# Eight-core RetNet/SWA decoder step: the retention calendar with one sample sequence a step, five of them in the gaps of the feed-forward, and the last four norm transposes behind other products

## The chip, the cores and the metric

One Trainium2 chip; the same program runs on 8 cores at once, each on its own data (one prompt of 2048 tokens and 16 sample sequences of 4 tokens). The metric is the device time of the slowest core in microseconds, as the median of several executions. The kernel before takes 2043.82 us.

## The reference, cut to what matters

Two layers, each a mixer and a SwiGLU feed-forward. The first mixer is retention with 4 heads (key 256, value 512); the second is sliding-window attention and is not touched. For a prompt the retention runs in 16 chunks of 128 tokens; for a sample it is one chunk of 4 tokens that starts from a stored state:

```
scores = einsum('bihd,bjhd->bhij', q, k) * decay
o = einsum('bhij,bjhe->bihe', scores, v)
o = o + einsum('bihd,bhde->bihe', q_dec, S)
S_new = exp(C * lg) * S + einsum('bjhd,bjhe->bhde', k_dec, v)
...
o = rms_norm(o)                                  # per head
y = (silu(g) * o) @ w_out
x = x + y;   x = x + swiglu(rms_norm(x, norm_ffn), ...)
```

Each core so has 16 samples x 4 heads = 64 sample states of 256 x 512 in float32 (512 KB), which are read from HBM, used, updated and written back, and 4 heads x 16 chunks = 64 chunks of the prompt.

## The kernel before, in words

Every engine runs one list of instructions written out by hand; semaphores join them. The retention stage is a loop of 64 **steps** k (head k // 16, chunk k % 16) in `pe_ret`, `act_ret`, `dve_ret`, `pool_ret`; SP issues the loads and stores of the sample states in `sp_ret`. In a step TensorE (PE) does, in this order: the scores (L585), the gate and value products of the next chunk (L502), a sample sequence, the transposes of the next key chunk (L511) and of the last gated output (L519), the key-value product (L692), perhaps a norm's transposes (L449), the output products (L705, L709), the product with `w_ret_out` of a chunk before (L534), and in two of four steps a slice of the q or k projection (L479). A step with a slice is called a long step here, one without a short step. The sum of L534's result into X is DVE's at L1016, in PSUM banks 0 and 1.

**A sample sequence** m is a chain over four engines: SP loads state m into one of three buffers (L1118), but only when state m-3 has been written back and the update of m-2 has been made; ScalarE (ACT) copies it to bfloat16 in a single buffer (`act_state`, L733), which waits for the products of m-1; PE makes its two pairs of products (`pe_state`, L601 and L605); DVE updates the state (`dve_s0`, L979); SP stores it. The products write banks 0 and 1, which L534 also uses. Bank 7 gathers the sample outputs of a head from its first to its last sequence.

**The calendar.** `SFIRST` and `SLAST` say in which steps a head's 16 sequences lie. Head 0 has steps 6 to 20, head 1 21 to 36, head 2 37 to 48, head 3 49 to 64, where step 64 stands for the first gap of the feed-forward. Where a head has fewer steps than 16, `_sample_plan` puts two sequences in some: step 13 of head 0, and steps 39, 41, 44 and 46 of head 2. These are doubled steps; the second sequence comes after the key-value product. The samples' own projections and sums hang on the calendar: `pe_sqk` (L479 in its 64-column form) two steps ahead of a head's first, `pe_svg` (L558) at the end of the step before it, `pe_sotr` (L616) and `pe_sy` (L626) two and three steps behind the last.

**The norm tiles.** Tiles 4 to 16 of the first norm are made in steps 0 to 9 (`NORMS`): ACT squares (L422), POOL takes the root, ACT scales (`act_ncp`, L439), PE transposes (`pe_nt`, L449), DVE writes them with the gain (`dve_ht`, L459). In steps 6 to 9 the transposes of a tile stand between the key-value and the output products of the same step in which the tile is scaled.

**The feed-forward** of layer 0 runs in units (L1175: 16 products of 512 columns for one of 22 blocks of 128 columns and one of 5 token slices; ACT silu L1183, DVE product L1198). After each unit comes a **gap**, in which leftovers of the retention are placed (`pe_ret_gap` and its like), and from gap 4 on one output product of 1024 columns (L1218), whose banks alternate between 4, 5 and 6, 7 (`out_bank`), drained by DVE (L1231). A unit's two banks alternate too, so unit n+2 waits for the product of unit n.

Of the kernel before, what the change touches and what calls it, by code (L numbers as in the profile page):

```python
# [88 lines left out]
SFIRST, SLAST = (6, 21, 37, 49), (20, 36, 48, 64)  # L89
SQK = {f - 2: h for h, f in enumerate(SFIRST)}  # L90
NORMS = {0: (NT,), 1: (4,), 2: (5, 6), 3: (7,), 4: (8, 9), 5: (10, 11), 6: (12,), 7: (13,), 8: (14,), 9: (15,)}

def _sample_plan():
    at = {}
    for h in range(RH):
        f, n = SFIRST[h], SLAST[h] - SFIRST[h] + 1
        twice = [f + (i + 1) * n // (NB - n + 1) for i in range(NB - n)]
        s = 0
        for k in range(f, f + n):
            for _ in range(2 if k in twice else 1):  # L100
# [101 lines left out]
class Mega:  # L202
# [433 lines left out]
    def pe_ret(self, q):  # L636
# [9 lines left out]
        for k in range(NK):  # L646
# [5 lines left out]
            ms = SAMPLES.get(k, [])  # L652
# [6 lines left out]
            if ms and not late:  # L659
                self.pe_state(q, ms[0], 0)  # L660
            if k + 1 < NK:
                self.pe_tokens(q, "v", k + 1, 4)
            if ms and late:
                self.pe_state(q, ms[0], 0)
# [9 lines left out]
            if k + 1 in SFIRST:  # L674
                self.pe_sktr(q, SFIRST.index(k + 1), bt)
# [7 lines left out]
            elif k + 1 in SFIRST:  # L683
                self.freed[bt] = ("act_sktok", 3 * SFIRST.index(k + 1) + 3)
            elif k + 1 < NK and k != 3:
                self.freed[bt] = ("act_ktok", k + 2)
# [123 lines left out]
    def act_ret(self, q):  # L810
# [8 lines left out]
        for k in range(NK):  # L819
            h, c = divmod(k, NT)  # L820
            ms = SAMPLES.get(k, [])
# [34 lines left out]
            for m in SAMPLES.get(k + 1, [])[:1]:  # L856
                self.act_state(q, m)
# [32 lines left out]
    def load_rope(self, q, s):  # L890
# [6 lines left out]
             31: ("ro2",), 32: ("rq3",), 33: ("rk3",), 39: ("rv3",), 43: ("rg3",), 47: ("ro3",), 48: ("fg0_0",), 53: ("fu0_0",), 59: ("fo0_0",)}  # L897
# [1163 lines left out]
```

## Time and profile before

| | us |
|---|---|
| median of 3 runs | 2043.82 (2041.67 to 2045.0) |
| the profiled execution | 2046.97 |
| its span, core 4, the slowest | 2045.3 |
| spans of cores 0 to 7 | 2042.7, 2037.0, 2024.3, 2037.8, 2045.3, 2038.7, 2036.0, 2044.4 |
| granted TensorE clock, mean by core | 0.978 to 0.986 |

A span goes from the first to the last instruction of a core; the profiled execution lies 1.7 us above its span. The retention stage fills the first 750 us of core 4. Times of rows are microseconds from the start of that core's span; the number behind the start is how long the group of instructions is busy, xN is how many they are, and the bracket is the idle time of the engine before them and what ended it.

### The profile page before, as it was taken

To read this page: it belongs to the slowest core of one execution; us is meant where nothing else is said; L and a number is where in the kernel's file an instruction comes from. 1 tells how busy PE (TensorE), PEld (TensorE's weight loads), DVE (VectorE), ACT (ScalarE), POOL (GpSimd) and SP (SyncE) were. 2 spreads that over 40 slices of the span, in tenths; PEclk is the share of its full clock that TensorE was granted. 3 is DMA by queue.
4 is the path that set the end of the run, shared out by engine and by line. 5 is a ranking of instruction groups with operands and counts; after the bars stand their busy time and mean duration, and the time that the engine had idled before them with its cause. 6 is when DMAs were issued, how large, how long until landed. Compare 5 with 4: busy or idle time off the path is not lost.

```text
span 2045.3 us, 30979 instructions; the slowest of 8 cores (2024.3 to 2045.3 us)
## 1 busy us (share of the span) xinstructions
PE 1864.5 (91%) x10646; PEld 867.1 (42%) x10850; DVE 1027.7 (50%) x1528; ACT 734.3 (36%) x1201; POOL 345.0 (17%) x543
## 2 busy tenths in 40 slices
PE   5789899998889999999999996899888999999998
PEld 2333344433334444444444443444443444444444
DVE  2456556655556673333433446566662434333444
ACT  3555444554445671111111145566665111111110
POOL 3322222221223320000000013223230000000000
PEclk9999999999999999999999998999998899999999
DMA  8535744655554371453114201200023330330104
GB/s 157 147 58 127 174 104 124 143 138 144 145 155 108 100 171 26 52 104 62 20 28 67 34 9 23 40 1 1 1 40 52 62 62 1 63 48 15 32 9 162
DMA packets 103831, 153.87 MB, mean 75 GB/s; under 512 B 6464, under 2 KB 56640, under 8 KB 103616
## 3 DMA queue, kind: packets, MB, share of 16 engines
q0 software_dynamic: 59920, 59.91, 20.5%
q1 hardware_dynamic: 42672, 89.87, 13.8%
q8 instruction: 91, 1.49, 0.3%
q10 hardware_dynamic: 1088, 2.10, 0.3%
q14 instruction: 60, 0.49, 0.1%
HBM read 167.08 MB, written 48.76 MB: 106 GB/s over the span
## 4 chain that ended last, share of the span: by engine, by line
PE 77%; issue 7%; DVE 7%; DMA 4%; ACT 4%; POOL 1%; DVEq 0%; ACTq 0%; another core or an unknown queue 0%; SPq 0%; POOLq 0%
PE PS L1175 30%; PE PS L1218 14%; PE PS L502 10%; PE PS L479 5%; PE PS L534 3%; PE PS L1407 3%; PE PS L1474 3%; DMA R<-w_ret_in 2%; PE PS L1395 1%; DVE R L979 1%; DMA R<-state 1%; DVE R L1658 1%; DVE R L459 1%; PE PS L601 1%; PE PS L605 1%
## 5 line engine op out<-in xcount | busy, mean ns | idle before, releaser
L1175 PE MATMUL PS<-R 128*128 128x512 bf16 (+1 forms) x3463 | 660.1, 343 | 4.2 <-issue 0.8
L1175 PEld LDWEIGHTS PS<-R 128*128 128x128 bf16 x3520 | 301.9, 98 | 347.1 <-issue 12.5
L1183 ACT ACTIVATE R<-PS 128x512 bf16<-128x512 f32 (+1 forms) x220 | 114.9, 522 | 764.3 <-PE PS L1175 764.2
L1218 PE MATMUL PS<-R 128*128 128x512 bf16 x1362 | 330.6, 382 | 16.6 <-DVE R L459 6.7
L1198 DVE TENSOR_TENSOR R<-R,PS 128x512 bf16<-128x512 bf16 (+1 forms) x220 | 130.4, 593 | 419.7 <-PE PS L1175 385.3
L1231 DVE TENSOR_TENSOR R<-R,PS 128x1024 f32<-128x1024 f32 x192 | 234.5, 1221 | 158.5 <-PE PS L1218 156.5
L502 PE MATMUL PS<-R 128*128 128x512 bf16 x1008 | 242.1, 386 | 4.6 <-DVE R L967 1.8
L1218 PEld LDWEIGHTS PS<-R 128*128 128x128 bf16 x1408 | 134.7, 98 | 171.2 <-issue 21.9
L979 DVE SCALAR_TENSOR_TENSOR R<-R,PS 128x1024 f32<-128x1024 f32 x64 | 78.2, 1221 | 133.2 <-PE PS L605 133.2
L502 PEld LDWEIGHTS PS<-R 128*128 128x128 bf16 x1024 | 94.6, 99 | 118.2 <-issue 28.6
L479 PE MATMUL PS<-R 128*128 128x512 bf16 (+1 forms) x621 | 122.8, 348 | 18.7 <-DVE R L1016 9.2
L534 PE MATMUL PS<-R 128*128 128x512 bf16 x492 | 123.8, 390 | 10.5 <-DVE R L979 4.7
L405 POOL DMA_DIRECT2D R<-w_ffn_in x24 | 21.9, 914 | 465.3 <-PE PS L1175 461.8
L1007 DVE SCALAR_TENSOR_TENSOR R<-R,PS 128x1024 f32<-128x1024 f32 x60 | 72.9, 1215 | 51.2 <-PE PS L692 51.2
L459 DVE TENSOR_TENSOR R<-PS,R 128x1024 bf16<-128x1024 bf16 (+1 forms) x68 | 80.1, 1186 | 33.1 <-PE PS L449 18.1
L738 ACT ACTIVATE R<-PS 128x512 bf16<-128x512 f32 x64 | 38.1, 595 | 161.1 <-PE PS L502 160.7
L1016 DVE TENSOR_TENSOR R<-R,PS 128x512 f32<-128x512 f32 x128 | 84.9, 678 | 18.6 <-PE PS L534 17.7
L479 PEld LDWEIGHTS PS<-R 128*128 128x128 bf16 x640 | 53.3, 99 | 88.2 <-issue 37.4
L449 PE MATMUL PS<-R 128*128 128x128 bf16 (+1 forms) x544 | 43.8, 228 | 49.5 <-ACT R L439 43.5
L439 ACT ACTIVATE R<-R 128x1024 bf16<-128x1024 f32 (+1 forms) x68 | 77.7, 1147 | 26.8 <-POOL R L433 26.7
L534 PEld LDWEIGHTS PS<-R 128*128 128x128 bf16 x512 | 48.2, 100 | 84.0 <-issue 37.4
L864 POOL TENSOR_SCALAR R<-R 128x1 f32<-128x1 f32 x64 | 26.3, 411 | 325.4 <-ACT R L802 325.4
(162 smaller groups left out, 2016.0 us busy)
## 6 DMA issues: line engine op xcount, KB each, us to landing
R<-state SPq DMA_DIRECT2D x64, 512.0 KB, 5.1
ss_out<-R SPq DMA_DIRECT2D x64, 512.0 KB, 3.5
R<-w_ffn_in POOLq DMA_DIRECT2D x16, 1024.0 KB, 11.3
R<-xp SPq DMA_DIRECT2D x16, 512.0 KB, 7.4
R<-w_ret_in POOLq DMA_DIRECT2D x8, 1024.0 KB, 14.4
R<-w_ffn_out POOLq DMA_DIRECT2D x8, 1024.0 KB, 10.8
yp<-R SPq DMA_DIRECT2D x16, 512.0 KB, 2.6
R<-w_ffn_in POOLq DMA_DIRECT2D x8, 768.0 KB, 8.6
```

The source lines that it names most:

```text
L439: q.e.activation(out=self.hb[j % 2][0:n, :], in_=self.X[0:n, t, :], func=AF.Copy, scale=self.nst[0:n, j % 2, 1:2]).then_inc(self.S["act_nc ...
L459: q.e.tensor_tensor(out=self.HT[:, :, t * 128:t * 128 + n], in0=self.psb(self.bank["nt", j])[:, :, 0:n], in1=self.gainT[:, gi, :].unsqueez ...
L479: ins = q.e.matmul(dst, lhsT=w[:, dc, oc * 128:(oc + 1) * 128], rhs=self.HT[:, dc, tok0:tok0 + n], start=dc == 0, stop=dc == 7)
L502: ins = q.e.matmul(self.ps(b), lhsT=self.HT[:, dc, c * 128:(c + 1) * 128], rhs=self.W[name][:, dc, :], start=dc == 0, stop=dc == 7)
L534: ins = q.e.matmul(self.ps(b + hf), lhsT=self.out_in(k)[:, ec, :], rhs=self.W[name][:, ec, hf * 512:(hf + 1) * 512], start=ec == 0, stop=e ...
L979: q.e.scalar_tensor_tensor(out=v, in0=v, scalar=g4[m // NB], in1=self.ps2(b), op0=ALU.mult, op1=ALU.add).then_inc(self.S["dve_s0"], 1)
L1016: q.e.tensor_tensor(out=xv, in0=xv, in1=self.ps(b + hf), op=ALU.add).then_inc(self.S["dve_x"], 1)
L1175: ins = q.e.matmul(self.ps(bb)[:, 0:n], lhsT=w[:, dc, u * 128:(u + 1) * 128], rhs=self.HT[:, dc, tok0:tok0 + n], start=dc == 0, stop=dc == 7)
L1183: q.e.activation(out=self.sgl[i % 2][:, 0:n], in_=self.ps(self.bank["unit", i])[:, 0:n], func=AF.Silu).then_inc(self.S["act_fs"], 1)
L1198: q.e.tensor_tensor(out=self.aT[k % 2][:, u, 0:n], in0=self.sgl[i % 2][:, 0:n], in1=self.ps(self.bank["unit", i] + 1)[:, 0:n], op=ALU.mult ...
L1218: ins = q.e.matmul(self.ps(b + hf), lhsT=a[:, u, tt * 128:(tt + 1) * 128], rhs=w[:, u, hf * 512:(hf + 1) * 512], start=u == 0, stop=u == G ...
L1231: q.e.tensor_tensor(out=xv, in0=xv, in1=self.ps2(b), op=ALU.add).then_inc(self.S["dve_fx"], 1)
```

## The change

The calendar becomes one sequence a step: head 0 in steps 5 to 20, head 1 in 21 to 36, head 2 in 37 to 52, head 3 in 53 to 68, where 64 to 68 are gaps 0 to 4 of the feed-forward. No step is doubled. The samples' projections and sums move with it: for head 0 two steps (`pe_sqk`) or one step (`pe_svg`) earlier, for head 3 four steps later; head 3's last sum goes from gaps 3 and 4 to gaps 8 and 9, and the tile of the sample tokens in the second norm from gap 6 to gap 12. The transposes of tiles 12, 13 and 14 stand one step later than their scaling, those of tile 15 at the end of step 9, behind a product with `w_ret_out` and ahead of the slice that reads them. Two weight loads are issued later (`rv3` in step 40 for 39, `fu0_0` in 56 for 53).

```diff
-SFIRST, SLAST = (6, 21, 37, 49), (20, 36, 48, 64)
-SQK = {f - 2: h for h, f in enumerate(SFIRST)}
+SFIRST, SLAST = (5, 21, 37, 53), (20, 36, 52, 68)
+SQK = {(2, 19, 35, 51)[h]: h for h in range(RH)}
+SKT = {(3, 20, 36, 52)[h]: h for h in range(RH)}
+SGAP = {g: 64 + g for g in range(5)}
...
-def _sample_plan():
...
+SAMPLES = {SFIRST[h] + i: NB * h + i for h in range(RH) for i in range(NB)}
...
@@ pe_ret
-            for m in ms[1:]:
-                self.pe_state(q, m, 0)
             if h == RH - 1 and c >= 3:
                 self.pe_nt(q, 1, c - 3, 4)
-            if k > 5:
-                for t in NORMS.get(k, ()):
-                    self.pe_nt(q, 0, t, 4)
+            if 7 <= k <= 9:
+                self.pe_nt(q, 0, k + 5, 4)
...
             if k <= 5:
                 for i, t in enumerate(NORMS.get(k, ())):
-                    self.pe_nt(q, 0, t, (7, 0)[i])
+                    self.pe_nt(q, 0, t, (7 if k < 5 else 4, 0)[i])
+            if k == 9:
+                self.pe_nt(q, 0, 15, 4)
...
@@ dve_ret
             self.dve_gated(q, k)
+            if k == 9:
+                self.dve_ht(q, 0, 15)
...
@@ pe_ret_gap
-            self.pe_state(q, NK - 1, 4)
-        elif gap == 1:
+        if gap in SGAP:
+            self.pe_state(q, SAMPLES[SGAP[gap]], 4)
+        if gap == 1:
             self.pe_y(q, NK - 1, 4)
-        elif gap == 2:
-            self.pe_nt(q, 1, 13, 6)
-        elif gap == 3:
-            self.pe_nt(q, 1, 14, 6)
+        elif gap in (2, 3, 4):
+            self.pe_nt(q, 1, 11 + gap, 6)
+        elif gap == 8:
             self.claim(q, 7)
             self.pe_sotr(q, RH - 1, 7)
-        elif gap == 4:
-            self.pe_nt(q, 1, 15, 6)
+        elif gap == 9:
             self.pe_sy(q, RH - 1, 7)
-        elif gap == 6:
-            self.pe_nt(q, 1, NT, 6)
+        elif gap == 12:
+            self.pe_nt(q, 1, NT, self.out_bank())
...
@@ act_ret_gap
+        elif gap == 4:
+            self.act_tas(q, RH - 1)
...
+        if gap in SGAP and SGAP[gap] < SLAST[3]:
+            self.act_state(q, SAMPLES[SGAP[gap] + 1])
```

PE in step 41 before, from its key-value product (L692) to its slice (L479): the rows L601 and L605 are a sample sequence.

```order
468 L519 MATMUL PS<-R 128x128 x4
469 L692 MATMUL PS<-R 128x512 x2
470 L601 MATMUL PS<-R 64x512 x2
471 L605 MATMUL PS<-R 128x512 x2
472 L705 MATMUL PS<-R 128x512
473 L709 MATMUL PS<-R 128x512 x2
474 L534 MATMUL PS<-R 128x512 x8
475 L479 MATMUL PS<-R 128x512 x16
```

The same place after the change (L507, L680, L690, L694, L522 and L467 are the lines of the transposes, the key-value, output, `w_ret_out` and slice products there).

```order
466 L507 MATMUL PS<-R 128x128 x4
467 L680 MATMUL PS<-R 128x512 x2
468 L690 MATMUL PS<-R 128x512
469 L694 MATMUL PS<-R 128x512 x2
470 L522 MATMUL PS<-R 128x512 x8
471 L467 MATMUL PS<-R 128x512 x16
```

The second sequence is gone from between the key-value and the output products; the first, behind the gate or the value product, stays.

PE in the feed-forward before, from unit 1 (the first L1175 here) to the first output product (L1218) in gap 4: L449 are norm transposes, L616 and L626 the last sum of head 3.

```order
740 L1175 MATMUL PS<-R 128x512 x16
741 L534 MATMUL PS<-R 128x512 x8
742 L1175 MATMUL PS<-R 128x512 x16
743 L449 MATMUL PS<-R 128x128 x8
744 L1175 MATMUL PS<-R 128x512 x16
745 L449 MATMUL PS<-R 128x128 x8
746 L616 MATMUL PS<-R 128x64 x4
747 L1175 MATMUL PS<-R 128x512 x16
748 L449 MATMUL PS<-R 128x128 x8
749 L626 MATMUL PS<-R 64x512 x8
750 L1218 MATMUL PS<-R 128x512 x8
```

The same after the change, from unit 1 (L1157) into gap 3; L589 and L593 are a sample sequence, L522 the last product with `w_ret_out`, L437 norm transposes.

```order
732 L1157 MATMUL PS<-R 128x512 x16
733 L589 MATMUL PS<-R 64x512 x2
734 L593 MATMUL PS<-R 128x512 x2
735 L522 MATMUL PS<-R 128x512 x8
736 L1157 MATMUL PS<-R 128x512 x16
737 L589 MATMUL PS<-R 64x512 x2
738 L593 MATMUL PS<-R 128x512 x2
739 L437 MATMUL PS<-R 128x128 x8
740 L1157 MATMUL PS<-R 128x512 x16
741 L589 MATMUL PS<-R 64x512 x2
742 L593 MATMUL PS<-R 128x512 x2
743 L437 MATMUL PS<-R 128x128 x8
```

Gaps 1 to 3, and gap 4 in the same way, get a sequence each, ahead of what stood there; L616 and L626 have left gaps 3 and 4.

DVE in step 9 before: the tile's write (L459) is between the chunk state (L1007) and the sums into X (L1016); L1027 is the gated output.

```order
96 L1007 SCALAR_TENSOR_TENSOR R<-R,PS 128x1024
97 L459 TENSOR_TENSOR R<-PS,R 128x8x128
98 L993 COPY R<-R 128x2x4
99 L994 TENSOR_TENSOR R<-R 64x256
100 L1016 TENSOR_TENSOR R<-R,PS 128x512 x2
101 L1027 SCALAR_TENSOR_TENSOR R<-PS,R 128x512
```

After the change step 9 writes two tiles (L447): tile 14 where tile 15 stood, and tile 15 behind the gated output (L1011).

```order
99 L991 SCALAR_TENSOR_TENSOR R<-R,PS 128x1024
100 L447 TENSOR_TENSOR R<-PS,R 128x8x128
101 L977 COPY R<-R 128x2x4
102 L978 TENSOR_TENSOR R<-R 64x256
103 L1000 TENSOR_TENSOR R<-R,PS 128x512 x2
104 L1011 SCALAR_TENSOR_TENSOR R<-PS,R 128x512
105 L447 TENSOR_TENSOR R<-PS,R 128x8x128
```

So the last tile that the slice of step 9 needs is written last in that step.

## Rows read from the trace of the kernel before

**Rows 1.** The page, busy time by engine, core 4.
```profile
PE 1864.5 (91%) x10646; PEld 867.1 (42%) x10850; DVE 1027.7 (50%) x1528; ACT 734.3 (36%) x1201; POOL 345.0 (17%) x543
```

**Rows 2.** What PE waited for, core 4, 500 to 600 us; sum, times, longest.
```profile
PE PS L601 <- ACT R L733: 12.1, 4, 4.9
```

**Rows 3.** Timeline of PE, core 4: L558 ahead of heads 2 and 3, steps 41 to 44.
```profile
452.19 1.92 PE L558 MATMUL PS<-R 128*64 128x512 bf16 x16 [1.78 <-DVE R L1016]
...
509.01 0.64 PE L601 MATMUL PS<-R 128*64 128x512 bf16 x2 [4.86 <-ACT R L733]
...
518.17 0.28 PE L585 MATMUL PS<-R 128*128 128x128 bf16 x2
...
529.75 0.28 PE L585 MATMUL PS<-R 128*128 128x128 bf16 x2
...
537.47 0.28 PE L585 MATMUL PS<-R 128*128 128x128 bf16 x2
...
600.82 1.92 PE L558 MATMUL PS<-R 128*64 128x512 bf16 x16 [1.79 <-DVE R L1016]
```

**Rows 4.** Timelines of SP and ACT, core 4: a state's load and its copy.
```profile
495.86 0.75 SPq L1118 DMA_DIRECT2D R<-state  x1
...
507.81 1.06 ACT L733 ACTIVATE R<-R 128x1024 bf16<-128x1024 f32 x1 [2.88 <-DMA R<-state]
```

**Rows 5.** The page, DMA issues, KB each, median us to landing.
```profile
R<-state SPq DMA_DIRECT2D x64, 512.0 KB, 5.1
```

**Rows 6.** Core 7: its span, and L558 ahead of heads 2 and 3 (PE timeline).
```profile
core 7: 2044.4 us, clock 0.978
...
454.52 1.92 PE L558 MATMUL PS<-R 128*64 128x512 bf16 x16 [1.79 <-DVE R L1016]
...
597.86 1.92 PE L558 MATMUL PS<-R 128*64 128x512 bf16 x16 [1.79 <-DVE R L1016]
```

**Rows 7.** Timeline of PE, core 4: starts of steps 13 and 14, L558 ahead of 21.
```profile
199.23 0.28 PE L585 MATMUL PS<-R 128*128 128x128 bf16 x2
...
214.05 0.28 PE L585 MATMUL PS<-R 128*128 128x128 bf16 x2
...
288.76 1.49 PE L558 MATMUL PS<-R 128*64 128x512 bf16 x12 [1.70 <-DVE R L1016]
```

**Rows 8.** Timeline of PE, core 4: steps 8 and 9, and the start of 10.
```profile
148.29 0.28 PE L585 MATMUL PS<-R 128*128 128x128 bf16 x2
...
155.62 0.61 PE L449 MATMUL PS<-R 128*128 128x128 bf16 x8 [2.07 <-ACT R L439]
...
158.44 0.28 PE L585 MATMUL PS<-R 128*128 128x128 bf16 x2
...
172.29 0.28 PE L585 MATMUL PS<-R 128*128 128x128 bf16 x2
```

**Rows 9.** Timeline of PE, core 4: starts of steps 51 and 52.
```profile
636.80 0.29 PE L585 MATMUL PS<-R 128*128 128x128 bf16 x2
...
644.96 0.28 PE L585 MATMUL PS<-R 128*128 128x128 bf16 x2
```

**Rows 10.** Timeline of all engines, core 4: the gaps of the first feed-forward.
```profile
754.65 1.22 DVE L979 SCALAR_TENSOR_TENSOR R<-R,PS 128x1024 f32<-128x1024 f32 x1 [0.26 <-PE PS L605]
...
757.75 1.15 ACT L439 ACTIVATE R<-R 128x1024 bf16<-128x1024 f32 x1 [1.20 <-POOL R L433]
...
759.60 3.62 PE L1175 MATMUL PS<-R 128*128 128x512 bf16 x15
...
763.50 3.62 PE L1175 MATMUL PS<-R 128*128 128x512 bf16 x16
...
774.72 1.89 PE L1218 MATMUL PS<-R 128*128 128x512 bf16 x8 [1.95 <-DVE R L1021]
...
786.78 1.89 PE L1218 MATMUL PS<-R 128*128 128x512 bf16 x8 [1.21 <-DVE R L459]
```

**Rows 11.** DMA issues of core 4, 740 to 800 us.
```profile
R<-w_ffn_in POOLq DMA_DIRECT2D x2, 1024.0 KB, 14.9
```

More of the change, by code:

```diff
@@ L651, in pe_ret @@
             c0 = cc * 128
-            ms = SAMPLES.get(k, [])
+            m = SAMPLES.get(k)
             late = bool(slices(k - 1)) or k in SFIRST
@@ L658, in pe_ret @@
                 self.pe_tokens(q, "g", k + 1, bg)
-            if ms and not late:
-                self.pe_state(q, ms[0], 0)
+            if m is not None and not late:
+                self.pe_state(q, m, 0)
             if k + 1 < NK:
                 self.pe_tokens(q, "v", k + 1, 4)
-            if ms and late:
-                self.pe_state(q, ms[0], 0)
+            if m is not None and late:
+                self.pe_state(q, m, 0)
             if k == 4:
@@ L673, in pe_ret @@
                 self.pe_ktr(q, k + 1, bt)
-            if k + 1 in SFIRST:
-                self.pe_sktr(q, SFIRST.index(k + 1), bt)
+            if k in SKT:
+                self.pe_sktr(q, SKT[k], bt)
             if k - 2 in SLAST:
@@ L682, in pe_ret @@
                 self.freed[bt] = ("act_sotg", SLAST.index(k - 2) + 1)
-            elif k + 1 in SFIRST:
-                self.freed[bt] = ("act_sktok", 3 * SFIRST.index(k + 1) + 3)
+            elif k in SKT:
+                self.freed[bt] = ("act_sktok", 3 * SKT[k] + 3)
             elif k + 1 < NK and k != 3:
@@ L836, in act_ret @@
                 self.act_ktok(q, k + 1)
-            if k + 1 in SFIRST:
-                self.act_sktok(q, SFIRST.index(k + 1))
+            if k in SKT:
+                self.act_sktok(q, SKT[k])
             if k - 2 in SLAST:
                 self.act_sotg(q, SLAST.index(k - 2))
-            for m in ms[1:]:
-                self.act_state(q, m)
             for t in NORMS.get(k, ()):
@@ L855, in act_ret @@
                 self.act_ssqr(q, SLAST.index(k))
-            for m in SAMPLES.get(k + 1, [])[:1]:
-                self.act_state(q, m)
+            if k + 1 in SAMPLES:
+                self.act_state(q, SAMPLES[k + 1])
     def pool_rs(self, q, k):
@@ L1074, in dve_ret @@
                 self.dve_sstm(q, SFIRST.index(k))
-            if ms:
-                self.dve_s0(q, ms[0], g4)
+            if k in SAMPLES:
+                self.dve_s0(q, SAMPLES[k], g4)
             self.dve_sf(q, k, g128)
-            for m in ms[1:]:
-                self.dve_s0(q, m, g4)
             if h == RH - 1 and c >= 3:
                 self.dve_ht(q, 1, c - 3)
-            if k > 5:
-                for t in NORMS.get(k, ()):
-                    self.dve_ht(q, 0, t)
+            if 7 <= k <= 9:
+                self.dve_ht(q, 0, k + 5)
             if k in SLAST:
                 self.dve_osum(q, SLAST.index(k))
-            for m in SAMPLES.get(k + 1, []):
-                self.dve_pads(q, m)
+            if k + 1 in SAMPLES:
+                self.dve_pads(q, SAMPLES[k + 1])
             for kk in outs(k):
@@ L1328, in act_ret_gap @@
             self.act_otg(q, NK - 1)
-            self.act_tas(q, RH - 1)
             self.act_nsq(q, 1, 14)
             self.act_ncp(q, 1, 14)
-        elif gap == 1:
-            self.act_ssqr(q, RH - 1)
         elif gap == 2:
@@ L1336, in act_ret_gap @@
             self.act_ncp(q, 1, 15)
-        elif gap == 3:
+        elif gap == 4:
+            self.act_tas(q, RH - 1)
+        elif gap == 5:
+            self.act_ssqr(q, RH - 1)
+        elif gap == 8:
             self.act_sotg(q, RH - 1)
-        elif gap == 5:
+        elif gap == 10:
             self.act_nsq(q, 1, NT)
             self.act_ncp(q, 1, NT)
+        if gap in SGAP and SGAP[gap] < SLAST[3]:
+            self.act_state(q, SAMPLES[SGAP[gap] + 1])
     def dve_ret_gap(self, q, gap):
-        if gap == 0:
-            self.dve_s0(q, NK - 1, self.g4)
-            self.dve_osum(q, RH - 1)
-        elif gap == 1:
+        if gap in SGAP:
+            m = SAMPLES[SGAP[gap]]
+            self.dve_s0(q, m, self.g4)
+            if m + 1 < RH * NB:
+                self.dve_pads(q, m + 1)
+            else:
+                self.dve_osum(q, RH - 1)
+        if gap == 1:
             self.dve_x(q, NK - 1)
-        elif gap == 2:
+        elif gap in (2, 3, 4):
+            self.dve_ht(q, 1, 11 + gap)
+        elif gap == 7:
             self.dve_gs(q, RH - 1)
-            self.dve_ht(q, 1, 13)
-        elif gap == 3:
-            self.dve_ht(q, 1, 14)
-        elif gap == 4:
-            self.dve_ht(q, 1, 15)
+        elif gap == 9:
             self.dve_sy(q, RH - 1)
-        elif gap == 6:
+        elif gap == 12:
             self.dve_ht(q, 1, NT)
```

21 lines of the change are left out of this document (3 added, 18 removed).

## The prediction

> **What bounds the kernel now.** The page comes first: PE is busy 91% of the span [rows 1], so time can only go where PE waits or computes something it needn't. The view of what PE waited for names the largest such place in the retention: between 500 and 600 us it waits four times for ACT's copy of a sample state, 12.1 us in all and up to 4.9 us at once [rows 2]. The timeline shows where: a doubled step's second sequence stands between the key-value and the output products, and the single bfloat16 buffer lets ACT begin its copy only when the first sequence's products are done. In step 41 the copy waits further, for the state itself: its load was issued at 495.86, and the copy started at 507.81, which is 11.9 us for a transfer that takes 5.1 us in the median [rows 4, 5]. Another state load can't be issued before the update two sequences back, and in a doubled step these follow each other closely.
>
> **Head 2's stretch, the largest term.** From `pe_svg` ahead of step 37 to `pe_svg` ahead of step 49 are 12 steps, and four of them are doubled. They take 600.82 - 452.19 = 148.6 us on core 4 [rows 3] and 597.86 - 454.52 = 143.3 us on core 7 [rows 6]. What would 12 steps with one sequence take? Head 1 is such a calendar: 16 steps from 288.76 [rows 7] to 452.19 [rows 3], 163.4 us. Four steps fewer are two long ones of 11.58 (518.17 to 529.75) and two short ones of 7.72 (529.75 + 7.72 = 537.47) [rows 3], 38.6 us, which leaves 124.8. About 2 us of head 1's stretch were a wait for weights of its own, so I take 123 (122.5 to 125). The stretch so gets shorter by 25.6 us on core 4 and by 20.3 us on core 7. That holds all of it: the waits, the slow products after the longest one, and the moved products themselves. What hides the single sequence afterwards is what hides it in head 1: a whole step between two copies. If that cover were gone a short step would cost up to the 4.86 of step 41.
>
> **Step 13** is the fifth doubled one: 214.05 - 199.23 = 14.8 us [rows 7] against 11.6 for a long step, 3.2 us.
>
> **Norm tiles in steps 6 to 9.** In each the transposes wait for ACT's scaling of the same step, 2.07 us in step 8 [rows 8], and steps 6, 7 and 9 look the same. One step later the scaled tile is long there. Step 8 takes 10.15 us now [rows 8]; a short step that already has its transposes one step behind takes 644.96 - 636.80 = 8.16 [rows 9], with the same list of work for ACT. So steps 6, 7 and 8 give 2.0 each, 6.0. Step 9 is where the stall goes: tile 15 is transposed behind the product with `w_ret_out`, and DVE writes it only behind the gated output. Counted from the step's start, the output products end near 6.9 us; then come ACT's square (0.8), POOL's root (1.2 with its hand-overs), the gated output (0.7) and the write (1.2), so the slice starts at about 11.2 and ends at 14.7, estimates from the same operations elsewhere in the trace. Step 9 takes 172.29 - 158.44 = 13.85 now [rows 8], so it loses 0.85. Sum 5.2 gained (bounds 2 and 8; above since PE's products ran slowly after the wait of step 6).
>
> **Head 0 one step earlier.** The samples' q and k products go to the end of step 2, behind the write of tile 6 in the bank they need, the first sequence to step 5. The same work leaves steps 4 to 6. I count nothing, between a loss of 2 us (PE must wait for that write, and DVE's rotations delay the scores' mask) and a gain of 1 us (`pe_svg` waits for tile 8 in place of tile 9).
>
> **Gaps 0 to 4, the price.** Before, the state's products ran only in gap 0, and unit 2 started at 759.60, unit 3 at 763.50, the first output product at 774.72 [rows 10]. After:
> - Gap 1: ACT scales tile 14 until 758.9 at the latest (757.75 + 1.15), some 0.6 earlier since a copy of the samples' sum is gone from before it, then copies the state (1.06 [rows 4]) until 759.4. PE has ended unit 1 near 758.0 (759.60 less the 1.7 of the product with `w_ret_out`), so it waits 1.5. The products are 0.65. Then the product with `w_ret_out` stands in the same banks and must wait for the update: unit 1's product on DVE, then 1.22 [rows 10], to about 761.8; it ends at 763.5. Gap 1 costs 3.9 us.
> - Gap 2: the load of this state can only be issued behind the update that ends at 755.9, so at 756.4, and two weight loads are then under way that take 14.9 us each [rows 11]. At 11.9, as in step 41 [rows 4], it lands at 768.3 and is copied at 769.4; unit 2 ended at 767.0. Wait 2.4, products 0.65: 3.1 us, 7.0 in all.
> - Gap 3: the copy stands behind the squares and the scaling of tile 15 on ACT: wait 0.7, products 0.65, 8.3 in all. The weights have landed by then, so gap 4's load takes 5.1.
> - Gap 4: the first output product takes banks 6 and 7. Bank 7 is free only after the last sequence, ACT's copy of its sum and DVE's add; on DVE the update (1.22) and the add (0.7) stand ahead of the write of tile 15 (1.2). I come to 4.2 us from the unit's end to the output product against 3.55 now (which held the 1.95 wait for the samples' last sum [rows 10]). So 9.0 in all.
> - Later: the samples' sum in gaps 8 and 9 costs 1.3 of products and about 0.9 where an output product waits for bank 7; the 1.21 wait behind tile 16 [rows 10] goes, since in gap 12 the bank is the one whose turn it is. Net +1.
>
> Sum 10 us lost. Bounds: 5 if every load lands in 5.1 and no wait but the banks' is left, 18 if the three loads of gaps 2 to 4 all take 11.9 us and hold ACT's queue, where the silus of the units stand behind the copies.
>
> One rule of the Trainium skill bears on this load. Its page "DMA: Bandwidth & Descriptors", section "Queues, rings and completion order", says that each of the 16 engines takes turns between the queue rows that have work, a packet at a time. Both weight loads are in one row and the state in another, so by that rule the state gets every second turn, takes twice its free time, 10.2 us as an estimate, and gap 2 would cost 1.4 rather than 3.1. The 11.9 of step 41, under one weight load and a store, speaks for somewhat more, and I went by it.
>
> **The sum**, core by core, since the slowest sets the time. Gains beside head 2: 3.2 + 5.2 = 8.4; loss 10; net +1.6. Core 4: 2045.3 - 25.6 + 1.6 = 2021.3. Core 7: 2044.4 [rows 6] - 20.3 + 1.6 = 2025.7. The others were up to 21 us shorter than core 4 and gained less. So the slowest span falls by 19.6. The profiled execution lies 3 us above the median of the runs, so both the run and the median fall alike: 2046.97 - 19.6 = 2027.4 and 2043.82 - 19.6 = 2024.2 us. The forecast is 2024.
>
> **The rivals.**
> - *The gaps take most of it back.* All three loads are slow, ACT's line carries it from gap to gap: 8 us more, 2032. For it: the chain of load, copy, products and update over two gaps is near 9.4 us with a free DMA, more than two gaps of 3.9. Against: the two weight loads, issued near 752, end near 767 [rows 11]. Chance 0.13.
> - *The doubled steps are not the cause.* If the 4.86 wait in step 41 comes from the weight load next to it, a single sequence there waits too. Then of the 12.1 us of waits [rows 2] the 4.86 stays and half as much again beside the next weight load, some 8 us: 2032. For it: the load really was slow. Against: in head 1 weights load just as often and no wait of this kind is seen. Chance 0.08.
> - *The transposes only move their wait.* Step 9 and the head-0 shift eat the 6 us: 2029. It lies within the forecast's own range.
> - *The gaps cost almost nothing*, as PE never waits and only the 2.6 us of products are added: 2016. Against: gap 1's bank and bank 7 are certain. Chance 0.06.
> - *Slower than before.* The pauses in the gaps bring TensorE to its lower clock, and it stays there while units with pauses follow. A unit of 3.62 then takes 7.2. From 20 / 3.6, that is 6 units at 1.2 GHz, the change is no gain, and all 9 units of gaps 0 to 8 would give 2056 less what they overlap, so about 2050. For it: after the 4.86 wait the two products take 0.64, slower than products do elsewhere. Against: that step had recovered before 518.17, since the next one is a normal 11.58 [rows 3], and no pause foreseen here is longer than 3.5. The page "TensorE: Matmul & The Clock Gate" of the Trainium skill, section "Part 1: The HAM clock gate", says that an idle array is set to 1.2 GHz and that sustained work releases it; with units of 16 products between the pauses this speaks for a short penalty. Chance 0.04.
>
> **How the numbers follow.** Forecast 0.69, the rivals 0.13, 0.08, 0.06 and 0.04. The forecast's own range is 2017 to 2031: loss in the gaps 5 to 14, norm tiles 2 to 8, head 0 from -2 to +1, head 2 by core 20 to 26. With the dearer rivals up to 2033 and the cheap one from 2015 the range is 2013 to 2034. A difference within 0.2%, 4 us, is about what a measurement of this kernel can't tell from no change. Faster by more than that 0.93, within it 0.03, slower 0.04.
>
> **What would show it.** The waits for L733 in head 2's stretch gone and the stretch near 123 us on every core; steps 7 and 8 at 8.2 us; in step 9 a wait for the write of tile 15 of about 2 us ahead of the slice; in gap 1 two waits (copy, then bank), in gap 2 a wait whose ACT side waits for R<-state; the first output product 9 us later against unit 0. It would be wrong if heads 2 and 3 showed new waits: the sums of head 2 now fall in steps 52 to 55, where ACT also makes norm tiles and a short step leaves it little idle time, or if unit rows in gaps 5 to 8 were still waiting for late silus.

## The result: 0.7% faster, two thirds of what was forecast

The changed kernel takes 2031.86 us in the median; the kernel before took 2045.0 us on the same chip. The ratio is 0.9934, with a 95% interval of 0.9921 to 0.9947: 13.5 us less (10.8 to 16.2), where the forecast said 19.6. The profiled execution took 2032.88 us. In some executions of either kernel the cores of one die show a lower granted clock and the time is longer (2169.01 us in one of the changed kernel, cores 4 to 7 at 0.89 to 0.90), and every ratio leaves these out. The 2031.86 lies just above the forecast's own range, 2017 to 2031, and inside the whole one, 2013 to 2034. The numbers of this document are microseconds; experiments ran on other chips or at other times, beside their own runs of the kernel before, and are compared by their ratios.

Engines of the changed kernel on its slowest core, 6, against [rows 1], and the groups that changed their size:

```profile
PE 1886.2 (93%) x10850; PEld 869.7 (43%) x10850; DVE 1028.1 (51%) x1528; ACT 732.8 (36%) x1201; POOL 346.0 (17%) x543
...
L1200 PE MATMUL PS<-R 128*128 128x512 bf16 x1408 | 339.3, 384 | 9.9 <-DVE R L447 8.7
...
R<-state SPq DMA_DIRECT2D x64, 512.0 KB, 5.4
```

The spans of its cores show that the gain is very unlike from core to core:

```profile
core 0: 2012.5 us, clock 0.983
core 1: 2023.8 us, clock 0.980
core 2: 2028.1 us, clock 0.980
core 3: 2026.0 us, clock 0.981
core 4: 2024.4 us, clock 0.982
core 5: 2025.6 us, clock 0.980
core 6: 2031.3 us, clock 0.978
core 7: 2022.0 us, clock 0.982
```

Core 4 lost 20.9 us (forecast 24.0) and core 7 lost 22.4 (forecast 18.7). But core 6, which was at 2036.0 before, lost only 4.7 and is now the slowest.

**Where the time went, by stretch.** The starts of the steps (the rows of the scores, L585 before and L573 after) and of the units cut every core's trace into stretches. Means over the 8 cores, worked out from those rows:

| stretch | before | after | gained | forecast |
|---|---|---|---|---|
| start to step 10 (norm tiles, head 0's shift) | 171.2 | 168.5 | 2.7 | 5.2 |
| step 13 | 15.7 | 11.3 | 4.4 | 3.2 |
| L558/L546 ahead of step 37 to unit 0 | 292.6 | 274.2 | 18.4 | 20.5 |
| unit 0 to the end | 1296.5 | 1308.0 | -11.5 | -10 |
| span | 2038.3 | 2024.2 | 14.1 | 18.9 |

The 20.5 is the prediction's 123 against the mean of the old stretch, 143.5. The missing 4.8 us are in three places: 1.3 in the first two rows, 2.1 in heads 2 and 3, 1.5 in the gaps; the steps that stand in no row gained 0.1.

**The doubled steps** are gone as foreseen. Core 4, PE, step 41 and what follows it; compare [rows 3], where the sequence waited 4.86:

```profile
439.96 1.92 PE L546 MATMUL PS<-R 128*64 128x512 bf16 x16 [1.79 <-DVE R L1000]
...
482.13 0.28 PE L573 MATMUL PS<-R 128*128 128x128 bf16 x2
...
493.56 0.27 PE L573 MATMUL PS<-R 128*128 128x128 bf16 x2
...
508.86 0.41 PE L589 MATMUL PS<-R 128*64 128x512 bf16 x2
```

The step is 493.56 - 482.13 = 11.4 long, the length of a long step. Over the cores, steps 39, 41, 44, 45 and 46 (two sequences in four of them) fell by 4.5, 6.0, 4.3, 1.8 and 3.9 us, 20.4 together, and nothing else between 37 and 48 grew.

Steps 37 to 48 as a whole take 117.0 us on every core now, 26.5 less than the old mean of 143.5. Of these, 5.6 are the projections of head 3's samples, which have left steps 47 and 48; with them the stretch would be 122.6, and the prediction's working gave 123. That work, and the sums of head 2, came back in steps 50 to 55, which take 6.1 more.

**Step 49 is where something came back.** It took 11.87 on every core before and takes 13.90 in the mean now, 17.56 on core 6. What PE and DVE waited for there on core 6, by the timelines of ACT, DVE and PE:

```profile
554.46 0.38 ACTq L1109 DMA_DIRECT2D sp_out<-R  x1
...
555.68 0.86 POOL L393 DMA_DIRECT2D R<-w_ret_out  x1
...
564.70 1.22 DVE L988 COPY R<-PS 128x1024 f32<-128x1024 f32 x1 [5.52 <-DMA sp_out<-R]
...
566.02 1.06 ACT L795 ACTIVATE R<-R 128x1024 bf16<-128x1024 f32 x1 [4.30 <-DVE R L988]
566.99 1.04 ACT L720 ACTIVATE R<-R 128x1024 bf16<-128x1024 f32 x1
...
568.17 0.64 PE L589 MATMUL PS<-R 128*64 128x512 bf16 x2 [3.41 <-ACT R L720]
...
569.28 3.59 PE L490 MATMUL PS<-R 128*128 128x512 bf16 x8
```

At the boundary between two heads the running state of the prompt is stored (L1109) and DVE may only write the next head's first state (L988) once it is out. Here the store takes some 10 us, beside a load of weights, a store and loads of sample states. DVE stands 5.5 us, ACT's copy of the running state (L795) stands behind it, and the copy of a sample's state (L720) behind that; PE waits 3.41 for it, and eight products then take 3.59 in place of 1.9. On core 4 the same boundary shows the other face, a wait for the weights loaded there:

```profile
567.74 3.38 PE L522 MATMUL PS<-R 128*128 128x512 bf16 x8 [3.02 <-DMA R<-w_ret_out]
```

Both faces stand in steps 17 and 33 of the kernel before too. In step 49 they are new: steps 47 and 48 held the projections of head 3's samples before and took 21.0 us together, and take 15.4 now. The two steps ahead of steps 17 and 33 take 15.4 in both kernels, so the waits come where the stretch ahead is short. A run that only lengthens it again was not made.

**The norm tiles.** Core 4, PE, steps 7 to 9, against [rows 8]:

```profile
135.37 0.28 PE L573 MATMUL PS<-R 128*128 128x128 bf16 x2
...
143.64 0.27 PE L573 MATMUL PS<-R 128*128 128x128 bf16 x2
...
151.80 0.28 PE L573 MATMUL PS<-R 128*128 128x128 bf16 x2
...
159.95 0.61 PE L437 MATMUL PS<-R 128*128 128x128 bf16 x8
163.23 3.61 PE L467 MATMUL PS<-R 128*128 128x512 bf16 x16 [2.67 <-DVE R L447]
166.68 0.28 PE L573 MATMUL PS<-R 128*128 128x128 bf16 x2
```

Steps 7 and 8 are 8.3 and 8.2, and the wait in step 9 is the one foreseen. The slice starts 11.4 after the step's start (11.2 foreseen) and the step takes 14.88 (14.7 foreseen). But on core 6 the same slice behind the same wait reads so:

```profile
151.94 0.28 PE L573 MATMUL PS<-R 128*128 128x128 bf16 x2
...
163.37 5.30 PE L467 MATMUL PS<-R 128*128 128x512 bf16 x16 [2.67 <-DVE R L447]
168.51 0.28 PE L573 MATMUL PS<-R 128*128 128x128 bf16 x2
```

Mean over the cores 15.93. Steps 6, 7 and 8 gave 3.3, 2.9 and 2.0 rather than 2.0 each; in step 6, and on five cores in step 7, the products behind the wait had been slow as well. Head 0's shift made steps 2 and 3 longer by 3.3 and 2.2, and steps 4 and 5 shorter by 0.5 and 0.9.

**The gaps.** PE of core 6; unit 0 starts at 721.85:

```profile
730.93 0.41 PE L589 MATMUL PS<-R 128*64 128x512 bf16 x2 [1.03 <-ACT R L720]
...
733.40 1.89 PE L522 MATMUL PS<-R 128*128 128x512 bf16 x8 [1.75 <-DVE R L963]
735.12 3.62 PE L1157 MATMUL PS<-R 128*128 128x512 bf16 x16
742.37 0.64 PE L589 MATMUL PS<-R 128*64 128x512 bf16 x2 [3.63 <-ACT R L720]
...
743.48 1.03 PE L437 MATMUL PS<-R 128*128 128x128 bf16 x8
744.31 5.56 PE L1157 MATMUL PS<-R 128*128 128x512 bf16 x16
...
750.92 3.62 PE L1157 MATMUL PS<-R 128*128 128x512 bf16 x16
...
758.58 3.51 PE L1200 MATMUL PS<-R 128*128 128x512 bf16 x8 [2.84 <-DVE R L447]
```

Gap 1 has its two waits, and unit 2 starts 13.3 after unit 0 here (9.6 before, 13.5 foreseen). So it does on core 0 too. On the other six cores it starts 13.8 to 14.9 after unit 0, 14.3 in the mean of all, since the product with `w_ret_out` is slow behind the same two waits, as on core 1:

```profile
731.10 3.44 PE L522 MATMUL PS<-R 128*128 128x512 bf16 x8 [1.75 <-DVE R L963]
```

Gap 2 waits 3.63 for the copy on core 6, the longest of all; on core 1 it doesn't wait, and the mean is 1.9. The timelines of SP and ACT on core 6 say why:

```profile
728.29 0.57 SPq L1100 DMA_DIRECT2D R<-state  x1
...
741.17 1.06 ACT L720 ACTIVATE R<-R 128x1024 bf16<-128x1024 f32 x1 [9.91 <-DMA R<-state]
```

From its issue to the start of the copy the load took 12.9 us here, 10.2 to 13.9 over the cores and 12.4 in the mean; the prediction went by 11.9. By the rule of the Trainium skill that the prediction weighed ("DMA: Bandwidth & Descriptors", section "Queues, rings and completion order") it would have been 10.2, as an estimate. Core 1 shows just that, the other seven show 10.6 to 13.9, and the measurement decides.

The first output product starts 36.7 us after unit 0, in the mean over the cores 35.6 against 24.7 before, so 10.9 later; 9.0 was foreseen. PE's waits between the two grew from 2.0 to 8.5 us in the mean. The work itself takes 24.8 on core 0, where none of it is slow, and 27.1 in the mean.

The clock granted in those stretches, core 6 (columns: stretch, length, busy time of PE, PEld, DVE, ACT, POOL with their counts, granted clock as a share of 2.4 GHz, DMA share, GB/s):

```profile
735.00:740.00 5.00, 3.74 (x18) 1.48 (x16) 0.91 (x2) 0.00 (x0) 0.00 (x0) 1.00 1.06 203
742.40:746.00 3.60, 3.60 (x16) 1.64 (x17) 2.96 (x6) 1.46 (x3) 0.07 (x1) 0.50 1.09 262
746.00:749.80 3.80, 3.80 (x13) 1.39 (x11) 0.49 (x1) 2.58 (x3) 0.71 (x2) 0.71 0.90 295
750.00:755.00 5.00, 5.00 (x32) 2.21 (x30) 3.79 (x7) 1.65 (x2) 0.00 (x0) 1.00 0.28 105
758.60:761.90 3.30, 3.30 (x8) 1.15 (x9) 0.00 (x0) 0.00 (x0) 0.00 (x0) 0.50 0.10 39
```

On core 6 the clock is at its lower level, 1.2 GHz, for some 3 to 6 us behind each of the two longer waits, and back at 2.4 GHz within the unit that follows or ahead of it. The rival in which it stays low for units on end did not happen; a short penalty did, about 2 us a time. The page "TensorE: Matmul & The Clock Gate" of the Trainium skill, section "Part 1: The HAM clock gate", says that sustained work releases the clock, and the trace agrees.

### The profile page after: what moved, and what is told of

Its sections match the earlier page's. It is cut to its first block, busy times and chain, and to the rows that moved or that the text cites. A ratio compares the mean times of both kernels' runs of the same rounds, so it can differ in the third digit from the quotient of the medians.

```text
span 2031.3 us, 31185 instructions; the slowest of 8 cores (2012.5 to 2031.3 us)
## 1 busy us (share of the span) xinstructions
PE 1886.2 (93%) x10850; PEld 869.7 (43%) x10850; DVE 1028.1 (51%) x1528; ACT 732.8 (36%) x1201; POOL 346.0 (17%) x543
## 4 chain that ended last, share of the span: by engine, by line
PE 79%; DVE 7%; issue 6%; ACT 3%; DMA 3%; POOL 1%; DVEq 0%; ACTq 0%; SPq 0%; POOLq 0%
PE PS L1157 30%; PE PS L1200 15%; PE PS L490 10%; PE PS L467 6%; PE PS L1460 3%; PE PS L1393 3%; PE PS L522 3%; DMA R<-w_ret_out 1%; PE PS L1381 1%; DVE R L447 1%; DVE R L1644 1%; DVE R L963 1%; DVE R L1000 1%; PE PS L589 1%; PE PS L1422 1%
## 5 line engine op out<-in xcount | busy, mean ns | idle before, releaser
L1157 PE MATMUL PS<-R 128*128 128x512 bf16 (+1 forms) x3520 | 666.1, 344 | 0.5 <-DVE R L1688 0.5
L1157 PEld LDWEIGHTS PS<-R 128*128 128x128 bf16 x3520 | 302.6, 98 | 348.0 <-issue 13.9
L1200 PE MATMUL PS<-R 128*128 128x512 bf16 x1408 | 339.3, 384 | 9.9 <-DVE R L447 8.7
L490 PE MATMUL PS<-R 128*128 128x512 bf16 x1024 | 243.0, 384 | 2.1 <-DVE R L951 1.1
L467 PE MATMUL PS<-R 128*128 128x512 bf16 (+1 forms) x640 | 129.4, 359 | 18.9 <-DVE R L447 9.7
L522 PE MATMUL PS<-R 128*128 128x512 bf16 x512 | 122.3, 382 | 9.8 <-DMA R<-w_ret_out 4.4
L467 PEld LDWEIGHTS PS<-R 128*128 128x128 bf16 x640 | 54.7, 102 | 93.7 <-issue 45.4
L447 DVE TENSOR_TENSOR R<-PS,R 128x1024 bf16<-128x1024 bf16 (+1 forms) x68 | 80.1, 1187 | 28.6 <-PE PS L437 14.6
L1000 DVE TENSOR_TENSOR R<-R,PS 128x512 f32<-128x512 f32 x128 | 85.4, 680 | 12.4 <-PE PS L522 11.6
L437 PE MATMUL PS<-R 128*128 128x128 bf16 (+1 forms) x544 | 43.9, 229 | 41.7 <-ACT R L427 35.8
L522 PEld LDWEIGHTS PS<-R 128*128 128x128 bf16 x512 | 47.1, 98 | 81.2 <-issue 32.4
L1547 ACT ACTIVATE R<-PS 128x1024 bf16<-128x1024 f32 x62 | 62.0, 1024 | 48.0 <-PE PS L1422 47.8
## 6 DMA issues: line engine op xcount, KB each, us to landing
R<-w_ffn_in POOLq DMA_DIRECT2D x16, 1024.0 KB, 12.9
```

The source lines that it names most:

```text
L447: q.e.tensor_tensor(out=self.HT[:, :, t * 128:t * 128 + n], in0=self.psb(self.bank["nt", j])[:, :, 0:n], in1=self.gainT[:, gi, :].unsqueez ...
L467: ins = q.e.matmul(dst, lhsT=w[:, dc, oc * 128:(oc + 1) * 128], rhs=self.HT[:, dc, tok0:tok0 + n], start=dc == 0, stop=dc == 7)
L490: ins = q.e.matmul(self.ps(b), lhsT=self.HT[:, dc, c * 128:(c + 1) * 128], rhs=self.W[name][:, dc, :], start=dc == 0, stop=dc == 7)
L522: ins = q.e.matmul(self.ps(b + hf), lhsT=self.out_in(k)[:, ec, :], rhs=self.W[name][:, ec, hf * 512:(hf + 1) * 512], start=ec == 0, stop=e ...
L1000: q.e.tensor_tensor(out=xv, in0=xv, in1=self.ps(b + hf), op=ALU.add).then_inc(self.S["dve_x"], 1)
L1157: ins = q.e.matmul(self.ps(bb)[:, 0:n], lhsT=w[:, dc, u * 128:(u + 1) * 128], rhs=self.HT[:, dc, tok0:tok0 + n], start=dc == 0, stop=dc == 7)
```

## The experiments

In the means below, "by step 10" is the start of step 10, and "first output product" is its start counted from unit 0, over the 8 cores of one profiled execution.

### The norm transposes alone

The kernel before, with only the transposes and writes of tiles 12 to 15 moved:

```diff
-            if k > 5:
-                for t in NORMS.get(k, ()):
-                    self.pe_nt(q, 0, t, 4)
+            if 7 <= k <= 9:
+                self.pe_nt(q, 0, k + 5, 4)
...
+            if k == 9:
+                self.pe_nt(q, 0, 15, 4)
...
```

(`dve_ht` moves likewise)

> The kernel before, with the transposes of tiles 12 to 15 moved as in the change and nothing else. Theory A (the norm move gives its 4 us of step 6 and 2 us each of steps 7 and 8, and step 9 takes 2.7 back): 5 to 6 us faster than before, with step 9 near 16.6 us. Theory B (the moved transposes only move their wait, and the small gain over steps 0 to 9 in the changed kernel is all they give): within 1 us of before.

Measured: ratio 0.9974 (0.9961 to 0.9986), about 5.3 us less. Step 10 starts 6.6 earlier (164.6 against 171.2); steps 6 to 9 take 13.8, 8.3, 8.2 and 15.6 in place of 16.8, 11.2, 10.1 and 13.9. Steps 6 to 9 alone give 6.1. So the tiles give what the first theory said, and a little more than the 5.2 of the prediction, although step 9 loses 1.7 and not 0.85 (nor the 2.7 of the first theory).

### Head 0 back to its old place

The changed kernel with head 0 in steps 6 to 20 and two sequences in step 13:

```diff
-SFIRST, SLAST = (5, 21, 37, 53), (20, 36, 52, 68)
+SFIRST, SLAST = (6, 21, 37, 53), (20, 36, 52, 68)
...
+TWICE = {13: 8}
...
```

> The changed kernel with head 0 put back to steps 6 to 20, step 13 doubled; norm move, heads 2 and 3 and the gaps as changed. Theory A (the move of head 0 costs 5 to 6 us in steps 2 to 5 and gives 3.2 in step 13): 2 to 3 us faster than the changed kernel. Theory B (the move of head 0 is free, and step 9 eats what the norm move gives): 3 us slower than the changed kernel.

Measured: 0.9935 (0.9917 to 0.9952), the same as the changed kernel. Step 10 starts 2.7 earlier than in the changed kernel (165.8), and step 13 takes 16.2 in place of 11.3. By these rows the first theory fell: the shift costs 2.7 by step 10 and not 5 to 6, and the single sequence in step 13 pays 4.9 for it and not 3.2. The second, that the shift is free and step 9 eats what the norm tiles give, fell as well. Together they put the shift some 2 us ahead, which the ratios can't tell apart.

### Later weights for the feed-forward

The changed kernel with the two weight loads of the gaps held back until the last state is there:

```diff
+        q.wait_ge("s0_0", 16 * 22)
+        self.load_w(q, "fg0_1")
+        self.load_w(q, "fu0_1")
...
-        self.load_w(q, "fg0_1")
-        self.load_w(q, "fu0_1")
```

> The changed kernel with the loads of the feed-forward's second group of weights issued after the last sample state has landed. Theory A (the gaps' loss of 11.7 us holds some 5 us for the state load that lands under two weight loads and for the slow products after that wait): 4 to 6 us faster than the changed kernel, the wait of gap 2 under 1 us, its copy behind tile 14's neighbours and no longer behind R<-state. Theory B (the gaps lose by the chain of copy, products and update alone): no change within 1 us.

Measured: 0.9911 (0.9895 to 0.9928). From unit 0 to the end 1305.2 against 1308.0, and the first output product at 33.3 against 35.6. The state of gap 2 is copied 4.4 to 5.1 us after its load was issued, and no core waits for it. On core 6, which waited 3.63 there, gap 2 now has no wait at all, and gap 3 a short one behind ACT:

```profile
726.50 3.62 PE L1157 MATMUL PS<-R 128*128 128x512 bf16 x16
730.04 0.41 PE L589 MATMUL PS<-R 128*64 128x512 bf16 x2
...
736.01 0.41 PE L589 MATMUL PS<-R 128*64 128x512 bf16 x2 [1.23 <-ACT R L720]
```

The weights in parallel were the reason for gap 2's wait. No unit waited for the weights that came later. What it is worth in all is less sure: the profile shows 2.8 us from unit 0 to the end, the ratios differ by 4.7 but their intervals overlap, and the first theory said 4 to 6.

### The product with `w_ret_out` ahead of the state in gap 1

```diff
+        if gap == 1:
+            self.pe_y(q, NK - 1, 4)
         if gap in SGAP:
             self.pe_state(q, SAMPLES[SGAP[gap]], 4)
-        if gap == 1:
-            self.pe_y(q, NK - 1, 4)
-        elif gap in (2, 3, 4):
+        if gap in (2, 3, 4):
...
```

(DVE's addition to the residual moves ahead of the update likewise)

> The changed kernel with the last product with w_ret_out ahead of the sample sequence in gap 1. Theory A (the 1.75 us wait for the banks is real path): unit 2 starts about 2 us earlier; the time falls by 0 to 2 us, since gap 2 then waits the longer for its state if that load is what bounds it. Theory B (the copy on ACT bounds gap 1, the bank wait lies in its shadow): no change at the start of unit 2.

Measured: 0.993 (0.991 to 0.9949), no change. Unit 2 starts 2.3 earlier (11.95 behind unit 0 in place of 14.27), and the first output product 1.0 later (36.6). A wait was removed and the next ones took it over: the sequence now waits 1.5 for its banks behind the sum into X, the update, and with it the next load, came no earlier, and gap 2 waits 2.2 to 6.3 for its state (0 to 3.6 before this edit).

### The gaps with all three

Later weights, the product first, and a third edit: the first output product takes banks 4 and 5, so that it need not wait for bank 7, and the samples' last sum, with the tile of the sample tokens, comes one gap later.

```diff
-        self.freed, self.turn = {}, 0
+        self.freed, self.turn = {}, 1
...
-        elif gap == 8:
+        elif gap == 9:
...
```

> The changed kernel with three edits in the gaps together: the second group's weights loaded after the last state, the last product with w_ret_out ahead of the sequence in gap 1, and the first output product in banks 4 and 5 in place of 6 and 7 (the samples' last sum one gap later to fit). Theory A (load under weight loads, bank wait of gap 1 and wait for bank 7 each are path, and the gain of the second was eaten only by the slow load): from unit 0 to the first output product 29 to 31 us against 35.6 in the changed kernel and 24.75 before; the time 5 to 7 us below the changed kernel. Theory B (each wait is covered by the next one in the chain of copy, products and update): 33 us as with the late weights alone, and no more than 3 us below.

Measured: 0.99 (0.9885 to 0.9914); unit 2 at 12.2, the first output product at 29.7, from unit 0 to the end 1303.0. Gap 4 of core 6 now reads:

```profile
748.56 1.89 PE L1200 MATMUL PS<-R 128*128 128x512 bf16 x8 [1.00 <-DVE R L963]
750.29 3.62 PE L1157 MATMUL PS<-R 128*128 128x512 bf16 x16
```

A wait of 1.00 in place of 2.84, and the product takes 1.89 in place of 3.51. Of the 11.5 us that the gaps cost, 5.0 can be had back.

### The retention's output weights one step earlier

```diff
-    LOADS = {5: ("rq1",), 6: ("rk1",), 8: ("rv1",), 12: ("rg1",), 15: ("ro1",), 17: ("rq2",), 19: ("rk2",), 24: ("rv2",), 27: ("rg2",),
-             31: ("ro2",), 32: ("rq3",), 33: ("rk3",), 40: ("rv3",), 43: ("rg3",), 47: ("ro3",), 48: ("fg0_0",), 56: ("fu0_0",), 59: ("fo0_0",)}
+    LOADS = {5: ("rq1",), 6: ("rk1",), 8: ("rv1",), 12: ("rg1",), 14: ("ro1",), 17: ("rq2",), 19: ("rk2",), 24: ("rv2",), 27: ("rg2",),
+             30: ("ro2",), 32: ("rq3",), 33: ("rk3",), 40: ("rv3",), 43: ("rg3",), 46: ("ro3",), 48: ("fg0_0",), 56: ("fu0_0",), 59: ("fo0_0",)}
```

> The changed kernel with the loads of w_ret_out for heads 1, 2 and 3 issued one step earlier (steps 14, 30, 46). Theory A (steps 17, 33 and 49, now 13.4, about 13.6 and 13.9 us against 11.6 for a long step, are long because these weights and the state of that step arrive late, and step 49's share is new since the steps before it got shorter): the three steps fall to about 12, 4 to 6 us in all. Theory B (the same bytes then delay the state of the step before): the steps' sum does not change, the time within 1.5 us of the changed kernel.

Measured: 0.9888 (0.9872 to 0.9905). Steps 17, 33 and 49 take 12.3, 11.5 and 11.9 in place of 13.4, 13.9 and 13.9. No core waits for these weights any more; the wait for the stored state remains on a few (core 6, step 49: PE waits 1.74 in place of 3.41). So step 49 gives back the 2.0 us that it had lost, and 17 and 33 another 3.5. By the ratios this edit gives some 9 us, and the intervals lie apart. The rest may be in the slowest core: in four executions of the changed kernel the slowest core's span is 5.7 to 7.1 us above the mean of the eight, and in four with this edit 3.5 to 5.5.

The same edit in the kernel before:

> The kernel before, with nothing changed but the three loads of the retention's output weights, each one step earlier (steps 14, 30, 46 in place of 15, 31, 47), as in the run of the changed kernel that did this and measured 0.9888. It tells how much of that gain belongs to the kernel before as well. Theory A: the waits at the boundaries between heads are of two kinds. Those in steps 17 and 33 stand in the kernel before too (14.15 and 13.58 us in the mean over the cores, against 11.34 without a wait), so they fall by 1 to 2.5 us each; step 49 has no wait in the kernel before (11.87 on every core), so nothing falls there. Sum 3 to 4 us, ratio near 0.9983. The changed kernel gained 2 us more from the same edit because its step 49 had a wait of its own. Theory B: the earlier load disturbs something else of the kernel before (a state's load in the doubled steps 45 and 46, whose waits then grow by 1 to 3 us): ratio 0.999 to 1.0, with steps 45 and 46 above 13.1 and 15.5.

Measured: 0.9964 (0.9941 to 0.9986). Steps 17 and 33 fell by 1.1 and 2.1, and step 49 stayed at 11.87 on every core, as the first theory said. But doubled steps 41 and 45 grew by 1.1 and 1.2 in this one execution, as the second had it, and the mean span fell by only 1.3 us. The ratio holds the first theory's 0.9983 and not the second's 0.999 to 1.0, but the rows show something of both. What they do show: the wait in step 49 belongs to the new calendar, those in steps 17 and 33 do not.

### Tile 15 written ahead of the gated output

```diff
-            self.dve_gated(q, k)
...
+            self.dve_gated(q, k)
```

(DVE's `dve_gated` of step 9 moves behind the write of tile 15)

> The changed kernel with DVE's write of tile 15 ahead of the gated output of step 9 in place of behind it. Theory A (the gated output stands in the path to the slice, and the slice then runs slowly after the wait): step 9 falls from 15.9 to about 14.3 us, the wait from 2.67 to about 1.7. Theory B (ACT's square and POOL's root are not what holds the write, the transposes are): step 9 unchanged within 0.3 us.

Measured: step 9 takes 14.2 in place of 15.9. The slice waits 2.01 (about 1.7 was expected) and takes 3.61 on all eight cores; core 6:

```profile
163.91 3.61 PE L467 MATMUL PS<-R 128*128 128x512 bf16 x16 [2.01 <-DVE R L447]
```

The ratio, 0.9913 (0.9896 to 0.9929), overlaps that of the changed kernel, 0.9934 (0.9921 to 0.9947); a gain of 1.7 us isn't told by it.

### All five edits

Later weights, product first, banks, earlier output weights, tile 15 first.

> The three edits of the gaps, the earlier w_ret_out loads and the reordered write of tile 15 together. Theory A (the terms are separate places on PE's path): 10 to 14 us below the changed kernel, 23 to 27 below the one before. Theory B (they overlap): no better than the best of the three alone.

Measured: 0.9854 (0.9838 to 0.9871), the fastest version here, about 30 us under the kernel before. The profiled execution took 2019.12. Steps 9, 17, 33 and 49 take 14.2, 12.7, 11.4 and 11.6; the first output product starts at 29.3 and the stretch from unit 0 to the end is 1302.3. The edits add up: their mean spans, 2013.0 against 2024.2, give 11.2, and singly the gaps gave 3.9 and the output weights 4.5 by mean span, and tile 15 1.7 by its step. By the ratios it is 16 us under the changed kernel, more than the profile's sum and than the 10 to 14 that were expected; here too the slowest core is nearer to the mean, 4.0 to 5.2 us above it in three executions.

## Why the prediction was right, and where it was off

- **The bound and the mechanism** held. PE was the engine whose waits counted, and the doubled steps' copies and loads were the largest of them: 20.4 us are gone from head 2's steps, with the single sequences hidden as in head 1, and the working behind the 123 holds on every core (122.6 with the projections). The rival in which the weight load of step 41 is the cause is out as far as this calendar shows: step 41 is 11.4 long on core 4, and steps 42 and 43 are 11.6 and 7.7, with that weight load issued at 482.51, right at the start of step 41 (before, it was issued 7 us ahead of that step).
- **The time** came out near what two rivals say, 2032, and neither of them is the reason: the doubled steps' waits are gone, and the gaps took 1.5 more than foreseen, not 8.
- **Heads 2 and 3** were off by 2.1 (18.4 in place of 20.5). The prediction saw that "about 2 us of head 1's stretch were a wait for weights of its own", took them off, and did not ask whether the same wait would come up in step 49. It did: step 49 got a wait of 2.0 that it hadn't had, for the old head's stored state and the new weights, where two steps of 21.0 us ahead of it had become 15.4. The moved work cost another 0.5 net, and step 38 gave 0.4. The prediction looked for new waits in steps 52 to 55; the new one was in step 49, at the boundary of the prompt's heads. The output weights one step earlier took it away.
- **The slowest core.** The prediction took cores 4 and 7 as the ones that decide and said that the others "gained less". By its own working core 0 would have gained more than core 7 (22.0 against 20.3 in head 2), but no core would have ended above the 2025.7 of core 7, so this cost the number nothing. Core by core the working did not hold. Core 6's stretch of head 2 was 141.5 (from 447.6 to 589.1), so it should have lost 18.5 there and ended near 2019, and it ended at 2031.3. It lost 12.8 between step 37 and unit 0, for step 49 alone took 17.56 there, 5.7 more than before, and its steps 17 and 33 grew by 2.3 and 1.3. Which core draws the long wait at a boundary changes from run to run (in the run with later weights it was core 7, 18.5). The mean is steadier: it fell by 14.1 us where the slowest span fell by 14.0, so the miss of the forecast lies in the terms of the mean.
- **Norm tiles**: 5.2 foreseen, 6.6 by step 10 when they are moved alone, 6.1 of it in steps 6 to 9. Step 9 lost 1.7 to 2.1 and not 0.85; the start of its slice was right within 0.2 us, but the slice was slow on some cores. Steps 6 and 7 gave 1 more each for the same reason turned round: with their waits the slow products behind them went too.
- **Head 0's shift** was counted as nothing (-2 to +1); it costs 2.7 by step 10, just outside. Step 13 gave 4.4 and not 3.2; the mean step was 15.7 and not core 4's 14.8.
- **The gaps**: 11.5 lost, 10 foreseen. The waits came out near the forecast: gap 1 has both, and gap 2 waited 1.9 in the mean against 2.4, up to 3.63 on core 6, where the load took 12.9 and not 11.9. What the sum had left out is the lower clock behind the waits, although [rows 3] showed a product at 0.64. On core 6 it added about 2 us to a unit (5.56 against 3.62) and 1.6 to an output product (3.51 against 1.89); up to the first output product it is 2.4 us in the mean (27.1 against 24.8 us of work), 0.8 of the miss being in gap 1 already (unit 2 at 14.3, foreseen 13.5).
- **Later in the feed-forward** the change costs 0.6 where 1.0 was foreseen.

Not tried: a second buffer for the prompt's running state, which should take the store's wait away. The waits that remain at the boundaries in the last version are of that kind (in step 17 of core 6 PE waits 3.03, while DVE waits 5.14 for the store); how much of the spread between cores they make is open.

## What to carry to other kernels

- A step that is made shorter leaves less time to every transfer that was hidden behind it. After pricing the wait that goes, list the loads and stores issued in the last two steps, and ask of each by how much it lands before it is needed now.
- The slowest of eight cores is the maximum over cores of stretches that vary, and one execution doesn't say which core it will be. Here the mean gain (14.1) gave the gain of the slowest span (14.0), and working it out core by core did not: core 6 was foreseen near 2019 and came out at 2031.3. Forecast the mean, and ask apart whether the change makes the waits that differ between cores longer or rarer.
- In a chain over several gaps, removing one wait moves nothing if the next load is only issued behind the same update. Look for the edit that starts the chain earlier or makes the transfer shorter, as here the later weights.

## What was not expected of the hardware

A wait of one length was followed by slow products or by normal ones. Behind 2.84 us for the same write, the same eight products took 3.51 on core 6 of the changed kernel and 1.89 on core 1:

```profile
752.67 1.89 PE L1200 MATMUL PS<-R 128*128 128x512 bf16 x8 [2.84 <-DVE R L447]
```

Behind 2.67 in step 9, the slice took 5.30 on core 6 and 3.61 on core 4; behind 2.01 it took 3.61 on every core. Behind the 1.75 of gap 1, which follows a wait of 1.03, eight products took 1.89 on core 6 and 3.44 on core 1. So waits of about 2 to 3 us in this kernel have two prices, themselves alone or themselves and about 1.6 more, and a mean over the cores holds both. And a load of 512 KB that takes 5.4 us in the median took 10.2 to 13.9 under two weight loads of 1 MB each; the store of 512 KB at the head's end, beside a weight load and two loads and two stores of sample states, took about 10.
